# Norm factors two tiles ahead in the front stage, and up-projection weights loaded one stage earlier

### What is the reference?

```python
def rmsnorm(x, g):
    return x * rsqrt(mean(x * x, -1) + EPS) * g

h = rmsnorm(x, g[0])
qkv, z, a, b, c_q, c_kv, k_rope = split(h @ w_in, cuts)
qkv = silu(causal_conv(qkv, conv_w))             # 12 groups of 128 channels
q, k, v = split(qkv); q, k = l2norm(q), l2norm(k)
o = gated_delta_rule(q, k, v, g, beta)           # in chunks
qf  = rmsnorm(c_q, q_norm)  @ w_uq               # up-projections
kvf = rmsnorm(c_kv, kv_norm) @ w_ukv
out_b = mla_attention(rope(qf), rope(kvf), v_b)
y = concat([rmsnorm(o) * silu(z), out_b]) @ w_out
x = x + rmsnorm(y, g[1])
```

### What was edited?

The sums of squares (ScalarE) and the factors (GpSimd) of tiles 8 and 9 are computed ahead of the loop over the groups, and in group c those of tile 10 + c rather than 8 + c; multiplication, transposes and copy of tile 8 + c stay in group c. The weights `wuq` and `wukv` get a place of their own in the last 7168 bytes of the region that x takes later; GpSimd issues their loads at the start of the chunked rule rather than of the attention, and the load of the last quarter of x waits until the attention's projections are done.

```diff
@@ lay_out
+    assert mx.top <= SB_LO + 65536 - 7168
+    mx = Map(nc, SB_LO + 65536 - 7168, SB_LO + 65536, "u")
+    k.wuq = mx.tile("wuq", (2, 768), BF16)
+    k.wukv = mx.tile("wukv", (2, 1024), BF16)
...
     m.top = core
-    k.wuq = m.tile("wuq", (2, 768), BF16)
-    k.wukv = m.tile("wukv", (2, 1024), BF16)
@@ pool_front
+        if hf == 0:
+            for t in (8, 9):
+                pool_front_rstd(k, t)
         for c in range(12):
             n = hf * 12 + c + 4
             if n < 24:
                 pool_group_load(k, n)
-            if hf == 0 and c < 8:
-                pool_front_rstd(k, 8 + c)
+            if hf == 0 and c < 6:
+                pool_front_rstd(k, 10 + c)
@@ act_front
+        if hf == 0:
+            for t in (8, 9):
+                act_front_sum(k, t)
         for c in range(13):
-            if hf == 0 and c < 8:
-                act_front_sum(k, 8 + c)
+            if hf == 0 and c < 6:
+                act_front_sum(k, 10 + c)
@@ pool_gdn
     stage_begin(k, pool, "gdn")
+    pool.dma_start(out=k.wuq, in_=d["w_uq"].rearrange("(kc kp) n -> kp kc n", kp=128)).then_inc(
+        S("wu_in").sem, S("wu_in").up("uq", by=16))
+    pool.dma_start(out=k.wukv, in_=d["w_ukv"].rearrange("(kc kp) n -> kp kc n", kp=128)).then_inc(
+        S("wu_in").sem, S("wu_in").up("ukv", by=16))
@@ sp_mla
     for q in range(4):
+        if q == 3:
+            sp.wait_ge(S("act_qk").sem, S("act_qk").at("k", 3, 3))
+            sp.wait_ge(S("dve_v").sem, S("dve_v").at("v", 3, 3))
         sp.dma_start(out=k.x[:, q * 4:(q + 1) * 4, :], in_=xv[:, q * 4:(q + 1) * 4, :]).then_inc(
             S("x_in").sem, S("x_in").up(q, by=16))
@@ pool_mla
     stage_begin(k, pool, "mla")
-    pool.dma_start(out=k.wuq, in_=d["w_uq"].rearrange("(kc kp) n -> kp kc n", kp=128)).then_inc(
-        S("wu_in").sem, S("wu_in").up("uq", by=16))
-    pool.dma_start(out=k.wukv, in_=d["w_ukv"].rearrange("(kc kp) n -> kp kc n", kp=128)).then_inc(
-        S("wu_in").sem, S("wu_in").up("ukv", by=16))
```

### Where does the old version spend its time?

The page is one execution under the profiler, slowest core; times in us unless marked ns, Lnnn a source line. Parts: engine busy times, 40 slices in busy tenths (PEclk is TensorE's granted clock), DMA queues, the critical chain, the costliest instruction groups (busy, mean ns, idle before and its releaser), DMA issues.

```text
span 2605.2 us, 34818 instructions; the slowest of 8 cores (2590.0 to 2605.2 us)
## 1 busy us (share of the span) xinstructions
PE 2136.5 (82%) x11666; PEld 1066.5 (41%) x11852; DVE 1113.8 (43%) x1423; ACT 1117.9 (43%) x2027; POOL 668.4 (26%) x618
## 2 busy tenths in 40 slices
PE   3679466647888888889999998787588889999998
PEld 1234255533333344444444443333244444444443
DVE  4466466655444334641121211788544642222111
ACT  3344377744333454752122211777564752122111
POOL 2233155531000141330041012344341430031002
PEclk9789678778888999999999999899799999999999
DMA  9153122216000450416402310343650405412411
GB/s 206 13 52 31 34 34 34 35 27 178 1 1 1 74 105 13 73 26 110 80 17 51 72 33 6 45 68 47 107 102 9 78 18 112 85 57 57 81 41 57
DMA packets 91892, 147.93 MB, mean 57 GB/s; under 512 B 31981, under 2 KB 56557, under 8 KB 86087
## 3 DMA queue, kind: packets, MB, share of 16 engines
q0 software_dynamic: 74320, 99.64, 24.2%
q1 hardware_dynamic: 17399, 46.05, 6.4%
HBM read 235.81 MB, written 8.45 MB: 94 GB/s over the span
## 4 chain that ended last, share of the span: by engine, by line
PE 67%; DVE 10%; ACT 9%; issue 8%; DMA 2%; POOL 2%; SPq 0%; POOLq 0%; ACTq 0%; DVEq 0%
PE ps L309 61%; PE ps L1032 1%; PE ps L1779 1%; PE ps L1778 1%; ACT PT L2109 1%; DVE tops L1861 1%; DVE xc_g L999 1%; DMA xs_f<-x 1%; ACT Pb_y L1321 1%; DMA wx<-o_w_in 1%; DVE xc L2800 1%; ACT junk L421 1%; ACT Qb_y L1330 1%; DVE xc L2765 1%; PE ps L2310 1%
## 5 line engine op out<-in xcount | busy, mean ns | idle before, releaser
L309 PE MATMUL ps<-hT,wgu 128*128 128x512 bf16 x2760 | 607.2, 380 | 9.2 <-ACT hT L2373 5.3
L309 PEld LDWEIGHTS ps<-hT,wgu 128*128 128x128 bf16 x2816 | 275.6, 98 | 340.1 <-issue 9.7
L2425 DVE TENSOR_TENSOR actT<-tmp,ps 128x512 bf16<-128x512 f32 x176 | 121.1, 688 | 484.6 <-PE ps L309 479.4
L442 POOL TENSOR_TENSOR x<-x,tmp 128x1024 f32<-128x1024 f32 x96 | 237.0, 2471 | 339.0 <-DVE tmp L435 339.0
L309 PE MATMUL ps<-wout,actT 128*128 128x512 bf16 x1378 | 305.2, 379 | 5.6 <-DVE actT L2425 4.0
L2390 ACT ACTIVATE tmp<-ps 128x512 f32<-128x512 f32 x176 | 105.2, 598 | 462.7 <-PE ps L309 462.7
L435 DVE SCALAR_TENSOR_TENSOR tmp<-ps,rs,gain 128x1024 f32<-128x1024 f32 x64 | 82.0, 1283 | 342.5 <-ACT rs L426 342.5
L309 PEld LDWEIGHTS ps<-wout,actT 128*128 128x128 bf16 x1408 | 136.9, 98 | 167.7 <-issue 5.8
L421 ACT ACTIVATE junk<-ps 128x1024 bf16<-128x1024 f32 x64 | 65.6, 1025 | 310.2 <-PE ps L309 309.4
L2244 POOL DMA_DIRECT2D wgu<-ffn_w_in x44 | 25.0, 569 | 510.4 <-PE ps L309 510.4
L309 PE MATMUL ps<-VW,PT 128*128 128x512 bf16 x498 | 114.9, 379 | 34.5 <-ACT PT L2109 29.7
(11 more groups left out here) (325 smaller groups left out, 3723.8 us busy)
## 6 DMA issues: line engine op xcount, KB each, us to landing
wgu<-ffn_w_in POOLq DMA_DIRECT2D x44, 1024.0 KB, 8.4
xs_f<-x SPq DMA_DIRECT2D x16, 512.0 KB, 15.3
gR_x<-gates SPq DMA_DIRECT2D x32, 256.0 KB, 5.4
x<-x SPq DMA_DIRECT2D x4, 2048.0 KB, 19.4
y<-x SPq DMA_DIRECT2D x16, 512.0 KB, 2.6
gain<-norm_gains SPq DMA_DIRECT2D x12, 512.0 KB, 4.8
wsl_g<-e_w_in POOLq DMA_DIRECT2D x24, 256.0 KB, 5.4
wout<-ffn_w_out POOLq DMA_DIRECT2D x2, 2816.0 KB, 30.7
```

What stands on the lines that cost most here:

```text
L309: ins = pe.matmul(out, a, b, start=(i == 0), stop=(i == len(pairs) - 1))
L442: pool.tensor_tensor(out=k.x[:, t, :], in0=k.x[:, t, :], in1=tmp[i % 2], op=ALU.add).then_inc(S("pool_x").sem, S("pool_x").up(st, t))
L2425: dve.tensor_tensor(out=k.actT[:, fc, tb * 512:(tb + 1) * 512], in0=k.sgate[n % 2], in1=bank(k, (n % 2) * 2 + 1), op=ALU.mult).then_inc(ac ...
```

### What were the times without the change?

| what | value |
|---|---|
| time, median of 3 runs | 2606.31 us (2602.64 to 2622.27) |
| the profiled execution's own time | 2606.67 us |
| its span, slowest core (all cores: 2590.0 to 2605.2) | 2605.2 us |
| busy share TensorE, VectorE, ScalarE, GpSimd | 82%, 43%, 43%, 26% |
| chain that ended last: TensorE, VectorE, ScalarE, issue, DMA | 67%, 10%, 9%, 8%, 2% |
| front stage, from the span's start to | 286 us |
| chunked rule, to | 567 us |

### What did the forecast say?

The prediction saw no engine full in the front, bound by a closed loop of waits across engines, and a weights' wait at the attention's start; 17 + 9.5 - 2 = 24.5 us saved gave 2582 us, range 2571 to 2593.

### What happened to the run time?

Run time stayed within half a per cent, down by 0.3%.

| | before | with the change |
|---|---|---|
| time, median of 20 runs each | 2607.37 us | 2601.31 us |
| ratio, 95% interval | | 0.997 (0.9955 to 0.9984) |
| span of the cores in the profiled execution | 2590.0 to 2605.2 us | 2573.2 to 2613.6 us |

The account below looks back on a forecast made before the run.

Parts of the forecast that it names:

- The closed loop through GpSimd, opened, saves 17 us: Front stage, eight projection groups: factors two tiles early cut a turn from 8.8 to 6.1 us; 17 us taken.
- What comes behind the loop keeps its length: Dense front stretch after the loop: clock 1.00 there; no loss priced except that some gain may return in the tail.
- The wait for the up-projection weights, 9.5 us, goes: Attention's start: TensorE waits for weights issued only then, 0.81 us issue and 8.72 us landing; all goes, 9.5 us.
- The transfers meet the constants, 2 us: Chunked rule's start: early weight loads meet its constants (landing 2.46 us in the chain) and the gates' round trip; 2 us charged.
- The sum: Whole kernel: 17 for the front plus 9.5 for the weights less 2 for the constants, 24.5 us saved.
- The strongest way to the other side: ScalarE's order keeps the front's loop; early weights delay constants and gates by the 9 us saved: 2608 us, no own chance.
- the likeliest class, within 1% (0.56): Whole kernel's time within 1% of before, chance 0.56; faster by over 1% had 0.40, slower by over 1% 0.04.

### Why was the prediction wrong?

**Main cause of the measured outcome.** The kernel is some 7 us faster (ratio 0.997) where 24.5 us were forecast, because the denser front brings six of eight cores, in the profiled execution, to a granted clock of 0.81 from 111 to 272 us. The opened loop itself kept its gain on them: the SiLU of the seventh group came 17.8 us earlier than before (149.2 instead of 167.0 us, means). But from there to the front's last SiLU, where TensorE is nearly full, it took them 134.3 us instead of 117.9 us, since 24 matmuls take 6.33 us at 0.81 and 5.20 us at 1.00. So they ended the front at 284.0 to 285.5 us (before 283.8 to 287.4 us), the two others at 269.9 and 271.9 us, and the slowest core sets the time. With the factors two tiles ahead alone the same happened on six cores (fronts at 284.6 to 287.6 us against 267.8 and 271.9 us), with the early weights alone on none. With the same instructions on zero tokens no stretch of 0.81 began at 111 us, and the compared runs took 2581 to 2585 us; the kernel before gained nothing from zeros (ratio 1.0005).

**The closed loop through GpSimd, opened, saves 17 us.** Right, on a core that keeps its clock. The forecast had 6.1 us a group and seven turns saved; measured were 6.3 us, six turns (51.7 to 37.8 us in the mean of eight cores), and a first group 3.3 us earlier where 1 us was allowed. (The forecast's own 8.8 less 6.1 makes 2.7 us a turn, not its 2.6, which changes little.) The last normalised tile came 17.6 us earlier in the mean of eight cores (163.6 to 146.0 us). The two clean cores, those without 0.81, ended the front 17.5 and 11.9 us earlier; with zero tokens on both sides six clean cores ended it at 268.5 us in the mean instead of 285.4 us.

**What comes behind the loop keeps its length.** This is the step that failed. The prediction took TensorE's work at "5.4 us, less if the clock rises" towards the 1.00 of one window behind the loop, and allowed only that "some may return in the tail". It had no term for a clock that falls. Six cores got 0.81, in the loop, where it cost nothing (6.3 us a turn at either clock), and in the dense stretch behind, where it returned 16.4 us: there 371 matmuls were done in 75 us where a clean core did 438. Nothing in the profile of before showed that level.

**The wait for the up-projection weights, 9.5 us, goes.** Right: the stretch from the chunked rule's last VectorE piece to the attention's first matmul fell from 11.4 to 1.9 us, the mean of eight cores.

**The transfers meet the constants, 2 us.** Right in mechanism, mis-sized: the start of the chunked rule is 5.7 us later behind the front's last SiLU (6.9 to 12.6 us). With the weights alone it was 12.3 us, with the loads put into a middle round of the chunked rule 6.8 us. A part is regained inside the rule: up to its end the stage grew by 3.5 us (278.6 to 282.1 us).

**The sum.** On core 6, a clean one, the terms measured 17.5 us for the front, 10.0 for the weights' wait, -4.3 for the constants, and -0.3 for all the rest (-2.1 in the chunked rule, +1.8 behind it), together 22.9 us beside the forecast 24.5. The other clean core, 7, gained only 6.2 us in all: its front 11.9 us, and its chunked rule and the work behind it were 8.6 us longer, for a reason that was not looked for. One core of one execution is thus weak evidence either way. Stronger are the zero tokens: there the mean core took 23.5 us less with the change than without (2576.6 and 2600.1 us, compared runs on two chips), and the median run took 2582.4 us. So in the mean the sum held where the clock did; a term for the clock is what it lacked.

**The strongest way to the other side** (ScalarE's order of work holds the loop at its old length) did not happen: a turn fell from 8.6 to 6.3 us. The gain was lost by a way that was not named. That the likeliest class, within 1% (0.56), came true tells little: it held the forecast itself (0.94%) as well as the result (0.3%).

**Still open.** What sets the 0.81 off. On the six cores it began 4 to 6 us after the clock had risen to 1.00 with TensorE busy in 3.95 to 4.00 of 4.00 us, while before seven of eight cores were at 0.50 to 0.55 in these microseconds. But with the factors ahead alone one core rose as early and was as busy (3.95 of 4.00 us) without getting it, so this is not enough. Opening the loop from group 4 alone, with the first groups as before, gave no 0.81 and fronts at 276.7 to 280.7 us, which points to these first groups; but that rests on one trace and two runs. It was not tried why two cores escape, nor why the dense stretch of before, all eight cores at 0.98 to 1.00, did not bring it. The level seems not to be the change's alone: in 7 of 19 compared runs of the kernel before on one of the chips two or more cores had a mean clock of 0.906 to 0.912, and these runs took 2620.8 to 2626.5 us beside 2600.9 to 2612.7 us for the other 12. One stretch of 161 us at 0.81 would lower a core's mean clock by about 0.012 (an estimate), which fits, but no trace of these runs was kept. So the second stretch of cores 2 and 3 with the change (882 to 1044 us), which made them the slowest, may well have come without it. It cost core 3 some 17 us (276.7 us instead of 259.9 us from the attention's end to the first feed-forward).

### What carries over to other kernels?

When a change makes TensorE denser on all cores at once, ask what clock the chip will grant then, and price the dense stretches behind it at the lower level too: here 0.81 for 161 us cost 16.4 us, nearly what opening a loop of waits over eight groups saved. The loop itself, where waits and other engines set the pace, lost nothing by the lower clock; the stretch in which TensorE was nearly full paid for it. List the spans and clocks of all cores first, since one core's chain of waits cannot show why the slowest of eight got slower. A load moved to the start of a stage meets that stage's constants; put into a middle round it delayed none of them here, and was early enough still.

### What did the runs show of the hardware?

- A granted clock of 0.81 (0.8125 in the record) as a steady level, between 1.00 and 0.50, for 161 us, on some cores of a chip and not on others, with the two cores of a pair (0 and 1, 2 and 3, 4 and 5) alike: 154, 302 and 154 us of it in the profiled execution.
- The onset at 111 us depends on the data: with zero tokens none began there, and the compared runs of the same instructions were 2581 to 2585 us beside 2592 to 2615 us.
- Once begun it stays: 14 of 18 stretches in the traces lasted 159 to 162 us (at 37, 63, 1790 and 2432 us began longer ones), and the one of 111 us still held at 258 us, through work that before was done at 0.98.
- At 0.81 the loop of waits turned in 6.3 us as at 1.00, while the stretch behind, with TensorE nearly full, took 134.3 us instead of 117.6 to 119.3 us.
- Two loads of 0.92 MB together (256 x 768 and 256 x 1024 in two bytes) lengthened the landing of a 512-byte constant from 2.0 to 2.8 us, over the eight cores, to 6.1 to 8.0 us, and the start of the stage by 5.7 us.
